# Windowed attention of a streaming encoder step: jobs issued in pairs instead of one by one

### Which function is being tuned?

```python
h = rmsnorm(x, g_mix[l])
qa, ka, va, cq, ckv, kpe, ga, gb = jnp.split(h @ w_in[l], SPLIT_IDX, axis=-1)
...
def swa_sink_attention(q, k, v, q_pos, k_pos, sink, table):
    s = jnp.einsum('bnqhgd,bnshd->bnhgqs', q, k).astype(jnp.float32) * (HD_A ** -0.5)
    s = s + rel_bias(q_pos, k_pos, table)[None]
    s = jnp.where(swa_visible(q_pos, k_pos)[None, :, None, None], s, NEG)
    sk = sink.astype(jnp.float32).reshape(1, 1, KV_A, G_A, 1, 1)
    m = jnp.maximum(jnp.max(s, axis=-1, keepdims=True), sk)
    e = jnp.exp(s - m)
    p = e / (jnp.sum(e, axis=-1, keepdims=True) + jnp.exp(sk - m))
    return jnp.einsum('bnhgqs,bnshd->bnqhgd', p.astype(v.dtype), v)
...
mixed = jax.nn.sigmoid(ga) * oa + jax.nn.sigmoid(gb) * ob
x = x + mixed @ w_out[l]
```

### What was edited?

TensorE takes two jobs at a time: transpose of job j, some gate blocks, transpose of job j+1, then in one group the scores of jobs j+2 and j+3 and the value products of jobs j and j+1, then more gate blocks (3 and 5 blocks around a pair of chunks, 2 and 2 around a pair of samples). The scores of a pair lie side by side in one pair of PSUM banks (before, every second job used a bank of the gate accumulators), and so do the outputs of a pair of value products. The gates of this stage now alternate between the two accumulators; so the first gate tile uses accumulator 1, the one of the last projection tile, and waits until that tile has been read. VectorE waits for the scores of both jobs, and ScalarE copies both outputs after both value products. The order of the gate's evacuation on VectorE and of its tanh and weight conversion on ScalarE is fixed by pair.

```diff
--- before.py
+++ after.py
@@ -119,10 +119,6 @@
 
 def gate_part(j):
 
-    if j < J_SA:
-        return 1 + j // 2, 4 * (j % 2), 4
-    if j < J_B:
-        return 1 + N_CHUNK // 2 + (j - J_SA) // 4, 2 * ((j - J_SA) % 4), 2
     if j < J_B + 2 * H_B:
         return GATE_B + 1 + (j - J_B) // 4, 2 * ((j - J_B) % 4), 2
     if j < J_B + 3 * H_B:
@@ -154,7 +150,31 @@
 
 def gate_acc(g):
 
-    return 1 if g in (GATES_A - 1, GATES - 1) else 0
+    return (g + 1) % 2 if g < GATES_A else int(g == GATES - 1)
+
+
+def window_fill(j):
+
+    p = (j - J_A) // 2
+    if j < J_SA:
+        g, k, cut = 1 + p, 0, 3
+        return (g, range(k, cut)) if j % 2 == 0 else (g, range(cut, KD))
+    p -= N_CHUNK // 2
+    g, k = 1 + N_CHUNK // 2 + p // 2, 4 * (p % 2) + 2 * (j % 2)
+    return g, range(k, k + 2)
+
+
+def window_ended(p):
+
+    if p <= N_CHUNK // 2:
+        return p
+    return 1 + N_CHUNK // 2 if p == N_CHUNK // 2 + 2 else None
+
+
+def window_started(p):
+
+    g, blocks = window_fill(2 * p)
+    return g if blocks[0] == 0 else None
 
 
 LOW_ORDER = [(k, n) for k in range(KH) for n in (0, 2)]
@@ -479,7 +499,12 @@
 
         def window_bank(s, g):
 
-            return psS[:, g, :] if s == 0 else acc[:, 1, g, :]
+            return psS[:, g, s * 2 * P:(s + 1) * 2 * P]
+
+        def window_out(j):
+
+            n = 4 * (CHUNK if j < J_SA else DEC_SEQ)
+            return slice(j % 2 * 2 * P, j % 2 * 2 * P + n)
 
         def score_bank(j):
 
@@ -973,8 +998,8 @@
                     last = act.activation(pT[0:rows, j % 2, cols], psT[0:rows, cols], ACT.Copy)
                 last.then_inc(s_pT, 1)
 
-            def out_copy(l, j, dst, src):
-                act.wait_ge(s_pv, l * JOBS + (j + 1))
+            def out_copy(l, j, dst, src, seen=None):
+                act.wait_ge(s_pv, l * JOBS + (j + 1 if seen is None else seen))
                 act.activation(dst, src, ACT.Copy).then_inc(s_o, 1)
 
             def exp_a(l, j):
@@ -994,11 +1019,11 @@
                 if j < J_SA:
                     c = j
                     out_copy(l, j, oaT[:, :, c * CHUNK:(c + 1) * CHUNK],
-                             psO[:, 0:4 * CHUNK].rearrange("p (j q) -> p j q", q=CHUNK))
+                             psO[:, window_out(j)].rearrange("p (j q) -> p j q", q=CHUNK), j // 2 * 2 + 2)
                 else:
                     t0 = SEQ + (j - J_SA) * DEC_SEQ
                     out_copy(l, j, oaT[:, :, t0:t0 + DEC_SEQ],
-                             psO[:, 0:4 * DEC_SEQ].rearrange("p (j q) -> p j q", q=DEC_SEQ))
+                             psO[:, window_out(j)].rearrange("p (j q) -> p j q", q=DEC_SEQ), j // 2 * 2 + 2)
 
             def exp_b(l, j):
                 s = j % 2
@@ -1026,6 +1051,21 @@
 
                 act.wait_ge(s_gate_evac, l * GATES + (g + 1))
                 act.activation(gate[:, g % 2, :], gate[:, g % 2, :], ACT.Tanh, scale=0.5).then_inc(s_sig, 1)
+
+            def window_jobs(l):
+
+                for p in range(J_B // 2):
+                    exp_a(l, 2 * p)
+                    exp_a(l, 2 * p + 1)
+                    turn_a(l, 2 * p)
+                    if window_ended(p) is not None:
+                        sigmoid(l, window_ended(p))
+                    if window_started(p) is not None:
+                        high(l, gate_unit(window_started(p)) + 1)
+                    turn_a(l, 2 * p + 1)
+                    out_a(l, 2 * p)
+                    out_a(l, 2 * p + 1)
+                sigmoid(l, GATES_A - 1)
 
             def jobs(l, first, last, exp, turn, out, lead):
                 exp(l, first)
@@ -1091,7 +1131,7 @@
                         act.activation(va_c[SEEN:KEYS_A, 4 * (r - 2):4 * (r - 1), :], free3(bank[r])[0:DEC_SEQ],
                                        ACT.Copy).then_inc(s_vprep_c, 1)
                 high(l, N_IN + 1)
-                jobs(l, J_A, J_B, exp_a, turn_a, out_a, 0)
+                window_jobs(l)
 
 
                 act.wait_ge(new_out, l * 64 + 64)
@@ -1239,10 +1279,8 @@
             def score_a(l, j):
                 s = j % 2
 
-                if j >= J_SA:
-                    wait_alone(pe, s_maxed, l * JOBS + (j - 1))
-                elif j >= 2:
-                    pe.wait_ge(s_maxed, l * JOBS + (j - 1))
+                if j >= 2 and j % 2 == 0:
+                    wait_alone(pe, s_maxed, l * JOBS + j)
                 if j < J_SA:
                     c = j
                     for g in range(KV_A):
@@ -1282,17 +1320,17 @@
 
             def pv_a(l, j):
                 wait_alone(pe, s_pT, l * JOBS + (j + 1))
-                if j >= 1:
+                if j >= 2 and j % 2 == 0:
                     wait_alone(pe, s_o, l * O_GROUPS + j)
                 s = j % 2
                 for g in range(KV_A):
                     r = slice(g * HD_A, (g + 1) * HD_A)
                     if j < J_SA:
                         nk = CHUNK if j == 0 else P
-                        last = pe.matmul(psO[r, 0:2 * P], vwin[0:nk, j, r], pT[0:nk, s, g * 2 * P:(g + 1) * 2 * P],
+                        last = pe.matmul(psO[r, window_out(j)], vwin[0:nk, j, r], pT[0:nk, s, g * 2 * P:(g + 1) * 2 * P],
                                          start=True, stop=True, skip_group_check=True)
                     else:
-                        last = pe.matmul(psO[r, 0:CHUNK], va_c[:, j - J_SA, r], pT[0:KEYS_A, s, r],
+                        last = pe.matmul(psO[r, window_out(j)], va_c[:, j - J_SA, r], pT[0:KEYS_A, s, r],
                                          start=True, stop=True, skip_group_check=True)
                 last.then_inc(s_pv, 1)
 
@@ -1365,7 +1403,7 @@
 
                 if blocks[0] == 0:
 
-                    if g > 0:
+                    if g > 1:
                         pe.wait_ge(s_gate_evac, l * GATES + (g if gate_acc(g) == gate_acc(g - 1) else g - 1))
                 for k in blocks:
                     slot = gate_unit(g, k) % 2
@@ -1382,6 +1420,26 @@
                                 new = False
                 if blocks[-1] == KD - 1:
                     last.then_inc(gate_full, 1)
+
+            def window_jobs(l):
+
+                score_a(l, 0)
+                score_a(l, 1)
+                gate_blocks(l, 0, range(3, KD))
+                for j in range(0, J_B, 2):
+                    turn_a(l, j)
+                    gate_blocks(l, *window_fill(j))
+                    turn_a(l, j + 1)
+                    if j + 2 < J_B:
+                        score_a(l, j + 2)
+                        score_a(l, j + 3)
+                        pv_a(l, j)
+                        pv_a(l, j + 1)
+                        gate_blocks(l, *window_fill(j + 1))
+                    else:
+                        gate_blocks(l, *window_fill(j + 1))
+                        pv_a(l, j)
+                        pv_a(l, j + 1)
 
             def jobs(l, first, last, score, turn, pv, ahead, lead, blocks):
                 for j in range(first, first + ahead):
@@ -1660,12 +1718,11 @@
                             last = pe.transpose(bank[r][0:DEC_SEQ, i * P:(i + 1) * P], vT[:, t0:t0 + DEC_SEQ], ident[:, :])
                     last.then_inc(s_vprep, 1)
 
-                pe.wait_ge(s_evac, T0 + (CREDIT + N_IN - 1))
+                pe.wait_ge(s_evac, T0 + (CREDIT + N_IN))
                 gate_blocks(l, 0, range(3))
-                pe.wait_ge(s_evac, T0 + (CREDIT + N_IN))
                 pe.wait_ge(s_vprep_c, l * 4 + 4)
                 pe.wait_ge(acache_loaded, l * 32 + 32)
-                jobs(l, J_A, J_B, score_a, turn_a, pv_a, 2, 0, range(3, KD))
+                window_jobs(l)
 
                 pe.wait_ge(s_cq, l * KQ + KQ)
                 for t, (u, first) in enumerate(UQ_AT):
@@ -1910,7 +1967,7 @@
 
                 if a is not None:
                     s, lo = a % 2, CHUNK if a == 0 else 0
-                    dve.wait_ge(s_scored, l * JOBS + (a + 1))
+                    dve.wait_ge(s_scored, l * JOBS + (a // 2 * 2 + 2))
                     if a < J_SA:
                         n, v, sink = 4, free3(probs[:, s, :])[:, :, lo:], sink_p[:, l, :]
                         for g in range(KV_A):
@@ -1986,6 +2043,16 @@
                 if g >= 2:
                     dve.wait_ge(gates_stored[g % 2], l * (8 * GATES) + 16 * (g // 2))
                 then(gev, dve.tensor_tensor(two(gate[:, g % 2, :]), acc2(gate_acc(g)), two(rstd[:, :]), ALU.mult))
+
+            def window_jobs(l):
+
+                for p in range(J_B // 2):
+                    window_step(l, 2 * p, None)
+                    window_step(l, 2 * p + 1, 2 * p)
+                    if window_ended(p) is not None:
+                        gate_out(l, window_ended(p))
+                    window_step(l, None, 2 * p + 1)
+                gate_out(l, GATES_A - 1)
 
             def jobs(l, first, last, step, lead):
                 step(l, first, None)
@@ -2287,7 +2354,7 @@
                                                              rstd_q[:, :], ALU.mult, ALU.mult))
```

(2 more changed lines are left out.)

### What did one profiled run look like?

How to read it: one execution, slowest core, us unless ns; L and a number is a source line. 1 busy time by engine, 2 the same in 40 slices (tenths; PEclk the granted TensorE clock), 3 DMA queues, 4 the chain that set the end, 5 groups by cost and what they waited for, 6 DMA issues and landing times.

```text
span 1806.6 us, 31608 instructions
## 1 busy us (share of the span) xinstructions
PE 1765.7 (98%) x12122; PEld 1693.3 (94%) x12122; DVE 1022.6 (57%) x1610; ACT 704.5 (39%) x1404; POOL 632.1 (35%) x517
## 2 busy tenths in 40 slices
PE   7999999999999999999999999999999999999998
PEld 7988887999999999999999888789999999999997
DVE  5564445474693755647547444455658655647463
ACT  5244345313442433334431643553134333334243
POOL 1322321234134454544333233113430444544533
PEclk9999999999999999999999999999999999999998
DMA  5233523442223131321222235144422231322312
GB/s 166 89 114 108 149 77 92 137 162 76 71 77 99 59 105 57 103 87 62 68 94 70 69 114 142 65 134 140 135 75 71 77 102 56 105 82 64 100 54 88
DMA packets 65167, 171.30 MB, mean 95 GB/s; under 512 B 8216, under 2 KB 16056, under 8 KB 64888
## 3 DMA queue, kind: packets, MB, share of 16 engines
q1 hardware_dynamic: 63896, 167.73, 28.9%
q10 hardware_dynamic: 1152, 1.97, 0.3%
HBM read 151.03 MB, written 19.43 MB: 94 GB/s over the span
## 4 chain that ended last, share of the span: by engine, by line
PE 91%; ACT 3%; DVE 3%; issue 1%; POOL 1%; DMA 1%; SPq 0%; POOLq 0%; DVEq 0%; ACTq 0%
PE acc L1539 37%; PE acc L1378 12%; PE acc L1616 11%; PE psU L1616 9%; PE acc L1571 4%; PE psS L1616 3%; PE acc L1485 2%; PE psU L1329 1%; PE psU L1343 1%; PE acc L1470 1%; PE acc L1308 1%; PE psU L1358 1%; POOL w_lo L706 1%; ACT w_hi L771 1%; DMA w_raw<-in_w 1%
## 5 line engine op out<-in xcount | busy, mean ns | idle before, releaser
L706 POOL TENSOR_TENSOR w_lo<-w_raw,w_hi 128x512 fp32r<-128x512 f32 x204 | 274.4, 1366 | 650.4 <-ACT w_hi L771 650.4
L771 ACT ACTIVATE w_hi<-w_raw 128x1024 fp32r<-128x1024 f32 (+2 forms) x194 | 173.9, 898 | 428.6 <-PE acc L1539 378.1
L716 POOL TENSOR_TENSOR w_lo<-w_raw,w_hi 128x256 fp32r<-128x256 f32 (+1 forms) x160 | 132.5, 850 | 239.8 <-ACT w_hi L771 239.8
L735 POOL TENSOR_TENSOR s_raw<-w_raw 128x512 f32<-128x512 f32 x72 | 106.3, 1477 | 246.5 <-DVE s_lo L2008 108.9
L2358 DVE TENSOR_TENSOR xT<-acc,xT 128x640 f32<-128x640 f32 x88 | 72.6, 825 | 198.6 <-PE acc L1539 164.6
L791 ACT ACTIVATE s_hi<-s_raw 128x512 fp32r<-128x512 f32 x144 | 90.3, 627 | 139.1 <-POOL s_raw L735 53.5
L1378 PE MATMUL acc<-h_hi,w_hi 128*128 128x320 f32 x512 | 137.7, 350 | 1.2 <-DVE gate L1988 1.2
L2008 DVE TENSOR_TENSOR s_lo<-s_raw,s_hi 128x512 fp32r<-128x512 f32 x144 | 113.9, 806 | 40.7 <-ACT s_hi L791 40.3
L2008 DVE TENSOR_TENSOR a_lo<-w_raw,a_hi 128x512 fp32r<-128x512 f32 x108 | 118.3, 1095 | 23.2 <-ACT a_hi L791 22.8
L1539 PE MATMUL acc<-h_hi,w_hi 128*128 128x320 f32 x512 | 118.6, 313 | 2.0 <-POOL w_lo L706 2.0
L1539 PE MATMUL acc<-act_hi,w_hi 128*128 128x320 f32 x518 | 118.6, 309 | 1.0 <-POOL w_lo L716 1.0
(11 more groups left out here) (348 smaller groups left out, 4835.0 us busy)
## 6 DMA issues: line engine op xcount, KB each, us to landing
w_raw<-in_w SPq DMA_DIRECT2D x116, 512.0 KB, 3.5
w_raw<-in_w_pairs SPq DMA_DIRECT2D x72, 512.0 KB, 3.6
w_raw<-in_w SPq DMA_DIRECT2D x48, 256.0 KB, 2.6
gates<-gate SPq DMA_DIRECT2D x32, 320.0 KB, 2.2
tmp<-gates SPq DMA_DIRECT2D x32, 320.0 KB, 3.2
w_raw<-in_w SPq DMA_DIRECT2D x32, 320.0 KB, 2.8
cb_t<-in_cb_t SPq DMA_DIRECT2D x16, 256.0 KB, 3.1
cb_v<-in_cb_v SPq DMA_DIRECT2D x16, 256.0 KB, 2.8
```

The source lines that it names most:

```text
L706: ins = pool.tensor_tensor(w_lo[:, s, a:b], w_raw[:, s, a:b], w_hi[:, s, a:b], ALU.subtract)
L716: ins = pool.tensor_tensor(w_lo[:, n % 2, a:b], w_raw[:, n % 2, a:b], w_hi[:, n % 2, a:b], ALU.subtract)
L735: pool.tensor_tensor(part_raw[o][:, :], x, y, op).then_inc(s_sum, 1)
L771: act.activation(w_hi[:, slot, 0:cols], w_raw[:, slot, 0:cols], ACT.Copy).then_inc(s_w_hi, 1)
```

### What were the times without the change?

| | |
|---|---|
| time, median of 3 runs | 1808.66 us (1808.41 to 1808.67) |
| span of the profiled execution | 1806.6 us |
| TensorE products busy | 1765.7 us (98%) |
| TensorE weight loads busy | 1693.3 us (94%) |
| VectorE busy | 1022.6 us (57%) |
| ScalarE busy | 704.5 us (39%) |
| GpSimd busy | 632.1 us (35%) |
| share of TensorE in the chain that ended last | 91% |
| gate products of this kind (L1378) in that chain | 12% |

### Faster or slower?

Change in run time: -0.41%.

The changed kernel takes 1803.28 us (median of 5, 1800.95 to 1803.88) against 1808.66 us before; the ratio is 0.9959 with a 95% interval of 0.9948 to 0.9969, so it is faster by 0.31% to 0.52%. The times of the changed kernel fall in two groups, two near 1801.0 us with a mean granted clock of 0.997 or 0.998 and three near 1803.6 us with 0.996; the profiled execution (span 1801.8 us, time 1803.55 us) is of the second.

A forecast was written before the change was run, and what follows sets the result against it. TensorE, working in program order, was taken to set the end of this stage. Per layer 2.8 + 1.9 - 0.9 - 0.4 = 3.4 us, twice 6.8 us, gave 1801.9 us, between 1798.0 and 1806.0.

The forecast's parts named there:

- The waits for ScalarE go.: Value products on TensorE: nearly all of the 2.8 us a layer spent waiting for ScalarE goes when jobs run in pairs.
- Fewer groups of gate products, each with a start of 0.19 us, ten fewer and so 1.9 us a layer.: Gate on TensorE: two groups per chunk pair for three, four per four samples for seven; 1.9 us a layer gained.
- The first gate tile waits, 0.9 us a layer.: Start of the stage: the first gate tile waits until VectorE has read the last projection tile; 0.9 us lost.
- New waits of 0.4 us in the sample pairs.: Sample pairs: only two gate blocks (1.95 us) stand between scores and first transpose; 0.4 us a layer of new waits.
- held operations as the risk: VectorE in sample pairs: 8 transposes a layer each wait 0.6 us, giving 1810.7 us; chance of slower 0.05.
- The work behind the stage keeps the gain.: After the stage: the work there starts from TensorE and keeps the gain, 6.8 us over two layers.

### Why was the prediction right in its total and wrong in two of its steps?

The forecast was 1801.9 us, 6.8 us below before, from four terms per layer: 2.8 us of waits for ScalarE gone, 1.9 us for fewer groups of products, 0.9 us lost at the first gate tile, 0.4 us of new waits in the sample pairs. The measured time is 1803.28 us against 1808.66, 5.4 us less, and in later runs on one chip, at the same mean clock (0.997 or more), 1801.46 against 1808.15, 6.7 us. That this is so near the forecast is luck: two terms were off by nearly the same amount, 2.8 and 2.65 us a layer, in opposite directions, and the gain does not come from where the forecast had put most of it.

The main cause of the measured gain: in pairs, TensorE spends less time on the same products, by about 4.7 us a layer. It does not stand still less in this stage: the 2.8 us of waits for ScalarE are gone, and 3.6 us of waits for VectorE stand in their place. With the sizes worked out below a layer gains 2.8 + 4.7 - 3.05 - 0.94 = 3.5 us, two layers 7.0. In the chunk half, where no new wait came, both kinds of gain count. A pair of chunks took 11.43 us before and takes 10.32 now; of the 1.11 us, 0.70 are shorter groups (gate 7.61 to 7.24, scores 1.30 to 1.19, value products 1.23 to 1.01) and 0.39 are a wait for ScalarE. With one gate block put back ahead of each value product of a chunk pair, the changed kernel took 1815.03 us as waits came back too, and a pair in which nothing waited took 9.81 us in place of 9.27, 0.54 longer. With only ScalarE's copy of the output moved ahead of its copy of the next job's transposed probabilities, and TensorE's order as before, TensorE still waited 2.4 us a layer, a pair took 11.31 us and the kernel was 1.0 us faster than before at the same mean clock. The sample half's share of the shorter work is read from the traces; no run changed its groups alone.

Step by step:

- **The waits for ScalarE go.** Right: value products waited 2.8 us a layer before and not at all after. The reason given, that the copy of the job before stands ahead of the value product, was right only in part. Two copies in a row stood ahead of the value product; with the output copy alone out of the way, 0.28 of the 0.39 us of a chunk pair's wait stayed. It took both scores (1.19 us) ahead of the value products to cover the copy of the transposed probabilities.
- **Fewer groups of gate products, each with a start of 0.19 us, ten fewer and so 1.9 us a layer.** Mis-sized: about 4.7. From the first transpose of a chunk to the first of a sample it was 45.73 us (111.47 to 157.20) and is 40.82 (112.13 to 152.95), 4.9 less, of which 0.73 + 0.40 + 0.40 + 0.71 = 2.2 are waits of before: 2.7 is work. From there to the end of the stage (157.36 to 179.67, and 153.11 to 175.78) 22.31 less 0.64 of waits became 22.67 less 3.05: another 2.05. The sum gave every group of the gate a start of 0.19 us. The gate pays none behind a transpose: three blocks there take 2.64 us, 18 x 0.147, with no start on top. So a pair of chunks went from three starts to one, not from three to two. The sum also left out that the small products get cheaper in a row (eight value products 1.01 us, twice four alone 1.16 or more).
- **The first gate tile waits, 0.9 us a layer.** Right: the trace has waits of 0.70 and 0.62 us, and from the transposes ahead of it (101.36 before, 100.95 after) the first gate product starts after 2.61 us in place of 1.67, 0.94 later.
- **New waits of 0.4 us in the sample pairs.** Mis-sized: 1.52, 0.15 and 1.38, together 3.05 us a layer, so that the sample half of the stage gained nothing (22.31 us before, 22.67 after). The 0.4 us fit the row of the jobs alone: the pair that met no subtraction waited 0.15, three such pairs would wait 0.45. What was put at nothing is the hold by GpSimd. The forecast named held operations as the risk, from one that took 1.06 us before, and gave them no term in the sum. The trace of before held more: that operation started at 161.73 and ended at 162.79, and GpSimd's subtraction ran from 160.27 to 162.78 (its row stands below this list); with the next weight unit, at 173.24, the same operation took 1.05 us. So it was a hold that comes back with the weight units, not a chance event. Before, jobs were issued two ahead one at a time and TensorE did not wait for it; in pairs only two gate blocks (1.96 us) stand between the small products and the next transpose, about as long as the row itself, and a hold of 1.8 or 1.5 us of the two operations became a wait of 1.52 or 1.38 on TensorE. With the subtraction in eight pieces in place of two the waits were 1.1 us a layer and the kernel 3.7 us faster at the same mean clock (1797.79 and 1801.46).
- **The work behind the stage keeps the gain.** Right for most of it, and not for the clock. In the profiled execution the stage gained 7.1 us in two layers and the span 4.8, since TensorE ran at half its clock for 6 to 7 us near the end of the second layer, which cost 3.15 us; the span's remaining 0.8 us lie in neither place. In a second profiled execution of the same kernel the clock did not fall there, and its span was 1799.7 us, 6.9 below the 1806.6 of before.

The row of the subtraction in the trace of before (start us, length us):

```profile
160.27 2.51 POOL L706 TENSOR_TENSOR w_lo<-w_raw,w_hi 128x512 fp32r<-128x512 f32 x2 [7.76 <-ACT w_hi L771]
```

The Trainium skill, on the page "TensorEngine Tiling (Array Packing)", section "Key Properties", says: "Changing tiling mode (not just tile) drains the TensorE". The trace agrees only in part: the 0.19 us are paid where the gate (128 by 128) follows scores of 64 rows or value products of 64 columns, and not where it follows transposes of 128 columns; but behind the first chunk's transpose, which has 64 columns too, three blocks took the same 2.64 us. Whether the 0.19 us are the drain or a weight load that can't be made ahead, no run here tells apart.

The Trainium skill, on the page "SBUF — State Buffer", section "SBUF: two separate sides", says that VectorE and GpSimd share a pair of ports which is locked for a whole instruction, and that a VectorE operation with two inputs in SBUF needs it against a GpSimd instruction that reads SBUF. The trace agrees: operations of one column, with two inputs in SBUF, lasted until about the end of GpSimd's instruction (0.94 and 1.22 us), the reduction just ahead of them, with one input in SBUF, took its usual 0.24 beside the same subtraction (156.00), and shorter GpSimd instructions shortened the hold to 0.2 us.

### What carries over to other kernels?

When small products alternate with large ones on TensorE, price the alternation from both sides: what the large group pays to start, by what it follows, and what the small ones pay for standing alone. When a change shortens the slack in front of a chain, look in the trace of before for operations of that chain that took several times their usual length, and for what ran beside them: a hold that cost nothing before becomes a wait. And a reordering that delays a value product delays every copy and exponential that stands behind it in another engine's program order.

### What was not expected of the hardware?

- The granted clock fell to half at the same place of the program, but not in every execution: in the second layer of the changed kernel's profile (1180 to 1188 us), and in the first layer when the subtraction was in pieces (294 to 302 us, down to 0.50). Ahead of it TensorE had waited 0.81 us for ScalarE; the profile of before has the same wait at 1186 us, the second profile of the changed kernel at 1179, and both kept their clock. The cause is open. On the chip of the experiments, the executions of the kernel before with the lower mean clock (0.995 or 0.996) were 3.2 us longer in the median (1811.4 and 1808.15).
- A single-column operation of VectorE took 1.22 us in place of 0.16 beside a GpSimd subtraction, and cutting that subtraction in pieces cost GpSimd a third more time (3.37 us in place of 2.53) and still made the kernel 3.7 us faster.
